# The product of B's row with x in the sample state update, made on GpSimd in place of VectorE

**Profile.** One profiled execution on the slowest core, in us unless ns is written; L12 is line 12 of the kernel. 1 busy time (PEld: TensorE's weight loads), 2 busy tenths in 40 slices (PEclk: granted clock), 3 DMA queues, 4 the chain that ended last, 5 costly groups with the idle time before them and its releaser, 6 DMA issues.

```text
span 827.0 us, 14206 instructions
## 1 busy us (share of the span) xinstructions
PE 760.8 (92%) x5888; PEld 613.5 (74%) x5888; DVE 517.8 (63%) x921; ACT 310.3 (38%) x613; POOL 39.5 (5%) x54
## 2 busy tenths in 40 slices
PE   5999999999999998999998989997989999866975
PEld 4999999999777876678875889997965555433432
DVE  5862889885889459998689498666552333303322
ACT  4454446554343353465653845343321110100000
POOL 0000000001101101111110000000000000000000
PEclk9999999999999999999999999998989999989898
DMA  9445555655627459989999666945869999999994
GB/s 373 155 160 204 166 191 198 241 180 171 204 104 253 156 189 333 324 286 328 343 365 342 232 248 256 356 160 190 365 255 386 420 420 421 421 420 421 420 421 170
DMA packets 36020, 232.57 MB, mean 281 GB/s; under 512 B 3920, under 2 KB 4200, under 8 KB 11488
## 3 DMA queue, kind: packets, MB, share of 16 engines
q1 hardware_dynamic: 27936, 199.56, 62.7%
q0 software_dynamic: 8016, 32.05, 11.6%
HBM read 216.72 MB, written 15.37 MB: 281 GB/s over the span
## 4 chain that ended last, share of the span: by engine, by line
PE 61%; DMA 15%; DVE 12%; SPq 6%; ACT 3%; issue 2%; POOL 0%; DVEq 0%; ACTq 0%; POOLq 0%
PE bank L563 16%; PE bank L955 11%; PE bank L551 11%; DMA M<-in_w_exp_gate 7%; SPq L1389 6%; PE bank L1118 3%; DMA M<-in_w_exp_down 3%; PE bank L620 3%; DMA M<-in_mem_v 2%; DVE M L2046 1%; DVE at_r L235 1%; DMA out_p_ssm<-M 1%; PE bank L1164 1%; PE bank L1096 1%; DVE M L2290 1%
## 5 line engine op out<-in xcount | busy, mean ns | idle before, releaser
L235 DVE TENSOR_TENSOR at_r<-W,at_r 128x1024 fp32r<-128x1024 f32 x100 | 121.2, 1222 | 75.0 <-ACT at_r L1535 44.7
L551 PE MATMUL bank<-HN,W 128*128 128x264 f32 x640 | 151.9, 391 | 0.0
L563 PE MATMUL bank<-at_r,at_r 128*128 128x264 f32 (+1 forms) x1152 | 142.3, 286 | 0.9 <-ACT M L1511 0.9
L563 PEld LDWEIGHTS bank<-at_r,at_r 128*128 128x128 f32 x1152 | 141.2, 190 | 1.4 <-DVE at_r L235 1.2
L551 PEld LDWEIGHTS bank<-HN,W 128*128 128x128 f32 x640 | 120.8, 191 | 24.8 <-issue 4.1
L955 PE MATMUL bank<-at_r,at_r 128*128 128x264 f32 x960 | 124.4, 292 | 6.2 <-DVE M L2286 3.8
L955 PEld LDWEIGHTS bank<-at_r,at_r 128*128 128x128 f32 x960 | 122.1, 195 | 7.4 <-DVE M L2286 4.7
L1511 ACT ACTIVATE M<-bank 128x264 f32<-128x264 f32 (+4 forms) x110 | 43.7, 407 | 152.0 <-PE bank L551 74.9
L1118 PE MATMUL bank<-M,W 128*32 128x256 f32 x1024 | 66.1, 413 | 19.4 <-DMA M<-in_w_exp_up 15.6
L1535 ACT ACTIVATE at_r<-W 128x1024 fp32r<-128x1024 f32 x60 | 62.5, 1053 | 16.4 <-PE bank L563 12.4
L1118 PEld LDWEIGHTS bank<-M,W 128*32 128x32 f32 x1024 | 33.5, 118 | 47.2 <-DMA M<-in_w_exp_up 16.7
(11 more groups left out here) (364 smaller groups left out, 947.6 us busy)
## 6 DMA issues: line engine op xcount, KB each, us to landing
W<-in_w_in SPq DMA_DIRECT2D x42, 1024.0 KB, 5.0
M<-in_w_exp_gate SPq DMA_DIRECT2D x32, 1024.0 KB, 24.3
M<-in_w_exp_up SPq DMA_DIRECT2D x32, 1024.0 KB, 24.9
M<-in_w_exp_down SPq DMA_DIRECT2D x32, 1024.0 KB, 25.2
W<-in_w_mem_kv SPq DMA_DIRECT2D x8, 1024.0 KB, 7.2
M<-in_mem_kT SPq DMA_DIRECT2D x8, 1024.0 KB, 6.7
M<-in_state_ssm POOLq DMA_DIRECT2D x8, 1024.0 KB, 10.6
out_s_ssm<-M POOLq DMA_DIRECT2D x8, 1024.0 KB, 8.3
```

The costliest lines, as they stand in the source:

```text
L235: return eng.tensor_tensor(low, x, high.bitcast(F32), ALU.subtract)
L551: mm = pe.matmul(bank[:, 0:n], w[:, k, P * c:P * (c + 1)], x[:, k, 0:n], start=(k == 0), stop=(k == KT - 1))
L563: mm = pe.matmul(bank[:, 0:n], w[:, k, :], x_[:, k, 0:n], start=(k + i == 0), stop=(k == KT - 1 and i == 2))
```

**Starting point.**

| what | value |
|---|---|
| time, median of 3 runs | 828.11 us |
| time of the profiled execution, its span | 828.75 us, 827.0 us |
| TensorE, VectorE, ScalarE, GpSimd busy | 760.8, 517.8, 310.3, 39.5 us |
| VectorE's piece 0 (line 2139), 8 times | 2292 ns each, first at 310.3 us, last at 442.5 us |
| VectorE's piece 1 (line 2143), 8 times | 2292 ns each, waits 12.2 us for ScalarE's decays |
| ScalarE's wait for a state load (line 1691) | 1.6 us, once |
| DMA from 300 to 460 us | the two large queues take 53.2% and 38.7% of 16 engines, 328 GB/s mean (whole span: 281 GB/s) |

**Reference program.**

```python
states = jnp.einsum('bclgn,bclgr,bclgrp->bcgrpn', bc, decay_end * dtc, xc)
def step(h, inp):
    s, d = inp
    return h * d[..., None, None] + s, h
...
y = (y_diag + y_off).reshape(b, L, H, P)
```

**Change tried.** The product of piece 0 goes to GpSimd's program, into the same T2. The first is made before the loop over the samples; the product of sample b + 1 is made after the store of sample b's state, once VectorE's piece 2 of sample b is done, and ahead of the loads for sample b + 2. VectorE's sum waits for the product by a new semaphore.

```diff
--- before.py
+++ after.py
@@ -1485,8 +1485,22 @@
                 pool.dma_start(outs["s_ssm"][b].rearrange("(j p) n -> p j n", p=P), HS[b % 2]
                                ).then_inc(sem(f"s_ssm_out{b % 2}"), 16)
 
+            def outer(b):
+
+                if b == 0:
+                    pool.wait_ge(sem("p_ssm_out"), 16)
+                pool.wait_ge(sem(f"bb_in{b % 2}"), 16 * (b // 2 + 1))
+                t2 = T2.rearrange("p (g j n) -> p g j n", g=4, n=STATE)
+                bcast = BB[b % 2][:, 0:512].rearrange("p (g n) -> p g n", g=4).unsqueeze(2).to_broadcast([P, 4, 4, STATE])
+                xdt = XS[:, :, b].rearrange("p (g j) -> p g j", g=4).unsqueeze(3).to_broadcast([P, 4, 4, STATE])
+                nc.gpsimd.tensor_tensor(t2, bcast, xdt, ALU.mult).then_inc(sem("outer_made"), 1)
+
+            outer(0)
             for b in range(BATCH_S):
                 store_state(b)
+                if b + 1 < BATCH_S:
+                    pool.wait_ge(sem("sample_y"), b + 1)
+                    outer(b + 1)
                 if b + 2 < BATCH_S:
                     pool.wait_ge(sem("sample_y"), b + 1)
                     load_bc(b + 2)
@@ -2129,19 +2143,12 @@
 
             def sample(b_, piece):
                 H = HS[b_ % 2]
-                if piece == 0:
-                    if b_ == 0:
-                        dve.wait_ge(sem("p_ssm_out"), 16)
-                    dve.wait_ge(sem(f"bb_in{b_ % 2}"), 16 * (b_ // 2 + 1))
-                    t2 = T2.rearrange("p (g j n) -> p g j n", g=4, n=STATE)
-                    bcast = BB[b_ % 2][:, 0:512].rearrange("p (g n) -> p g n", g=4).unsqueeze(2).to_broadcast([P, 4, 4, STATE])
-                    xdt = XS[:, :, b_].rearrange("p (g j) -> p g j", g=4).unsqueeze(3).to_broadcast([P, 4, 4, STATE])
-                    link(v.tensor_tensor(t2, bcast, xdt, ALU.mult))
-                elif piece == 1:
+                if piece == 1:
                     dve.wait_ge(sem("state_decayed"), b_ + 1)
+                    dve.wait_ge(sem("outer_made"), b_ + 1)
                     h2 = H.rearrange("p j n -> p (j n)")
                     done(dve, v.tensor_tensor(h2, h2, T2, ALU.add), "state_new")
-                else:
+                elif piece == 2:
                     t2 = T2.rearrange("p (g j n) -> p g j n", g=4, n=STATE)
                     bcast = BB[b_ % 2][:, 512:1024].rearrange("p (g n) -> p g n", g=4).unsqueeze(2).to_broadcast(
                         [P, 4, 4, STATE])
```

**Effect.** Run time went up by 1.2%.

The kernel with the change took 837.57 us, the median of 4 runs (836.21 to 841.19), beside 827.27 us for the kernel before (the three runs of before and one more, 823.01 to 829.76). The ratio is 1.012, with a 95% interval of 1.008 to 1.0161: about 10 us slower. The profiled execution has a span of 836.2 us, where the one of before had 827.0.

What follows compares the result with a forecast made beforehand. The prediction took TensorE to set the pace, and summed 828.1 + 2.3 (first product) - 0.9 (freed VectorE) + 1 (later loads) + 0.5 (hold-up) = 831.0 us, range 827 to 837.

Steps and rivals of the forecast that it cites:

- The hold-up of VectorE: VectorE's operations with two inputs in SBUF, behind a GpSimd product: perhaps 0.5 us net for each of three samples; 0.5 summed.
- The first product on the chain: First sample's product, at 310.33: on GpSimd taken as twice VectorE's 2.29 us, first sum 2.3 us later (0 to 4.6).
- The later loads: GpSimd's loads behind the products: last sample's state load about 3.8 us later, charged 0 to 3 us, 1 us likeliest.
- The freed time of VectorE: Other seven products off VectorE: may give TensorE 0 to 1.5 us of the second gap; 0.9 us taken off.
- 95% busy: VectorE's busy share, given as the reason why freeing it may give TensorE 0 to 1.5 us.
- the first gap: TensorE's idle time in the 20 us from 310, about 2.2 us, with VectorE on the chain of waits.
- the second: TensorE's idle time in the 20 us after the first gap's stretch, 1.5 us, of which 0 to 1.5 might be regained.

**Why the prediction was wrong.**

The direction was right and the size was not: 837.57 us was measured, where 831 was predicted with 827 to 837 as the range. Slower by over 0.5% had a chance of 0.4, less than the 0.5 for a change within 0.5%.

**The hold-up of VectorE was seen and mis-sized; this is the step that failed.** The prediction gave it "perhaps 0.5 us net for each of three samples" and put 0.5 us into the sum, which is not even three times that. In the trace of the changed kernel three of VectorE's operations lasted 2.35, 2.95 and 3.20 us longer than the same operations before, 8.5 us together, all three on the chain that ended last, and each ended within 0.15 us of the end of the product on GpSimd. This is the main cause of the slowdown. It was also shown apart from the change: with extra products on GpSimd that nothing waits for but its own next loads, and all of VectorE's work left as it was, the kernel took 836.65 us, 1.04% more than before. With GpSimd making only the three products that met those operations, it was 0.81% slower; with four others on GpSimd, beside which no operation of VectorE was held, it took 829.1 us, which can't be told from before.

The prediction gives no working for its 0.5 us; "net" sets a saving against the hold-up. The traces show no saving there. VectorE's 2.29 us went from in front of its sum, where it then waited for ScalarE's decays (that wait grew from 12.2 to 24.9 us), and the hold-up came behind the reduction, on the way to the attention's exponentials and TensorE. They lie at different places and don't cancel.

The Trainium skill, SBUF — State Buffer, section Who interferes with whom, says that a VectorE instruction with two inputs in SBUF contends with a GpSimd instruction that reads SBUF, that copies and tensor-scalar operations can contend in their two-port modes, and that the loser blocks fully. The trace agrees: 3.10 us for a 128x4 operation of 0.15 us. With GpSimd only writing zeros, about as long, in the product's place, the 128x4 operation took 0.15 us again, a tensor-scalar pair still took 3.40 us in place of 0.67, and the kernel took 829.71 us, 0.26% above before, with an interval that just about reaches no change. By that rule the price is what is left of GpSimd's instruction, whatever the size of VectorE's, and the prediction should have used it so.

**The first product on the chain: right in kind, over-sized.** The prediction charged 2.3 us for it, with VectorE's duration doubled. GpSimd's product took 3.63 us against 2.29, and the first sum came 1.44 us later after the transfer it waits for. With that product alone put back on VectorE, TensorE reached the sample attention's line 833 1.5 us earlier, counted from the start of that transfer, of the 9.4 us that the change had cost by then; the kernel took 834.55 us, still 0.82% above before: a minor part. The Trainium skill, GPSIMD Engine Reference, section Elementwise, has 4.50 us for an add of this size; here the product, whose two inputs are broadcast, took 3.63 us, and the measurement decides.

**The later loads: charged 1 us, at most 0.6 shown.** The last sample's load did go later, by some 3 us beyond TensorE's lag, where 3.8 were predicted. But TensorE was 10.3 us behind ahead of its waits for mem_v and 11.0 behind them. With the loads put ahead of the products the kernel took 837.35 us. The products then met other operations of VectorE, held by 2.61 and 4.25 us, so that run alone doesn't prove the loads free; but with zeros written in the products' place, and the loads as late, the kernel took 829.71 us, and with four products on GpSimd, three of them ahead of loads, the time was that of before, 0.15% above with an interval that holds zero.

**The freed time of VectorE: 0.9 us were taken off, none was shown.** "95% busy" was the prediction's reason; it is the figure of the first gap (19.05 of 20 us), while the second, where the gain was put, has 18.33, or 92%. Between 310 and 330 us VectorE's busy time fell to 14.54 us and TensorE's too, from 17.77 to 14.76. From 330 to 350 us TensorE was busy for 19.14 us in place of 18.55, but at a granted clock of 0.91 on average, between its two levels of 1.2 and 2.4 GHz, behind a stretch in which it had stood idle for 5.2 us; before it was 1.00, the upper level. 19.14 x 0.91 is less than 18.55, so this is no gain in work either. With all eight products on GpSimd where they hold up little, the kernel took 828.56 us, no faster than before (ratio 1.0016, 0.9991 to 1.0041).

The terms on the chain, 1.44 for the first product and 8.5 for the three hold-ups, make 9.9 us. The profiled executions stand 10.3 us apart at line 833, of which 0.95 were there before the first product began; that leaves 9.4, half a microsecond less than the sum.

**What to carry to other kernels.**

Before an elementwise operation goes to GpSimd, list what VectorE does in the microseconds that follow its start: every operation there with two inputs in SBUF, and every copy or tensor-scalar operation from SBUF to SBUF, can cost the rest of GpSimd's instruction, even one of 0.15 us. If the operation must go there, start it beside reductions and reads of PSUM, and cut it into shorter instructions; here that, together with a tile of its own, took the cost from 1.2% to none that can be measured, and the three were not tested apart. And ask first whether VectorE's time in front of the moved operation was needed: a busy share of 95% did not make it so, since in five of the eight samples the next operation waited for another engine (12.2 us in all).

**What the runs showed of the hardware.**

- Three products on GpSimd held three operations of VectorE for 8.5 us together, and with them alone the kernel was 0.81% slower; with four others, beside which no operation was held, no cost could be measured.
- The hold-up works in both directions: GpSimd's product took 5.74 us in place of 3.63 when it began 0.05 us after a VectorE operation of 2.29 us with two inputs in SBUF.
- Of one sample, two half products on GpSimd (3.90 us) let VectorE through in between, and held one operation in each half, by 0.62 and 1.58 us.
- GpSimd filled 128x2048 numbers in 1.81 us, and such fills left VectorE's 128x4 additions at 0.15 us while they held a tensor-scalar pair for 3.40 us.
